# A transformer block on eight cores: the first stage in another order, with other loads first

### What is the reference?

```python
h = rmsnorm(x, norm1_g[l])
p = h @ w_in[l]
q, k, v, f_logit, u, sv, gates = jnp.split(p, splits, axis=-1)
logf = jax.nn.log_sigmoid((f_logit + b_f[l]).astype(jnp.float32))
y_a = forgetting_attention(q.reshape(heads), k.reshape(heads), v.reshape(heads), logf)
y_b = spatial_gating(jax.nn.gelu(u), jax.nn.gelu(sv), ln_v_g[l], ln_v_b[l],
                     w_sgu[l], b_sgu[l]) @ w_b[l]
...
def rmsnorm(x, g):
    xf = x.astype(jnp.float32)
    y = xf * lax.rsqrt(jnp.mean(xf * xf, axis=-1, keepdims=True) + EPS)
    return (y * g.astype(jnp.float32)).astype(x.dtype)
```

### What does the change do?

The list of items is new, and so are the order of the chunks and of the loads. Chunks 4, 5 and 6 come first. The U weights are issued directly after the SV weights, these after the first quarter of x instead of the third, and the second chunk's x after the first half of the U weights. The SV blocks of the second chunk are computed from x times the norm's gain, without the token's factor; that factor comes from 32 matmuls of one column (token_sums), and goes into the scale of the GELU that empties the bank. The first twelve units use six banks, and the first seven SV blocks have a buffer each. The items w48 and w20 are gone; w6 is there.

```diff
-CHUNKS = [4, 5, 0, 1, 6, 2, 7, 3]
-OWN_POS = [0, 1, 4, 6]
+CHUNKS = [4, 5, 6, 0, 1, 2, 7, 3]
+OWN_POS = [0, 1, 2, 6]
 STAGE1 = """
-w16 x0.0 x0.1 n0 w20 s0 s1 s2 s3 r0 c0 x1.0 x1.1 c1 c2 w48 n1 u0 x2.0 u1 x2.1 u2 u3 s4 c3 bias n2 s5 m0 x3.0 s6 x3.1
-f1 s7 u4 n3 m1 x4.0 u5 u6 x4.1 f0 v0 u7 r1 v2 f2 n4 x5.0 m2 x5.1 v3 v1 c4 f3 n5 x6.0 x6.1 c5 m3 q1 k3 v4 n6 s8 m4 u8
-u9 m5 x7.0 x7.1 c6 s9 s10 f4 f6 n7 c7 u10 k6 v5 f5 q4 u11 f7 z s11 u12 cum r2 u13 off v7 c8 c9 s12 s13 m6 u14 a0 c10
-a1 c11 s14 s15 r3 a2 m7 v6 a3 k0 a4 a5 m8 k1 a6 a7 k7 a8 a9 c12 m9 a10 a11 k4 c13 q0 c14 c15 m10 m11 u15 k2 m12 m13 k5
-score q6 m14 m15
+w16 x0.0 x0.1 n0 w6 G0 s0 s1 s2 s3 x1.0 U0 u0 u1 u2 u3 x1.1 G4 g1 r0 n1 t1 f0 U4 s4 s5 s6 c0 s7 c1 u4 u5 x2.0
+u6 u7 x2.1 bias m0 v0 m1 c2 c3 v1 f1 r1 n2 k1 m2 q1 m3 c4 c5 x3.0 s8 m4 s9 m5 x3.1 s10 c6 c7 s11 m6 u8 u9 m7 u10 u11 f2
+r2 n3 x4.0 v2 c8 x4.1 v3 f3 n4 x5.0 k3 k2 x5.1 v4 f4 n5 x6.0 q2 c9 x6.1 v5 f5 k4 n6 x7.0 u12 x7.1 u13 s12 n7 f6 v6 k6 f7
+z s13 u14 cum off v7 c10 s14 c11 u15 a0 a1 s15 r3 a2 k0 a3 a4 m8 a5 k5 a6 a7 k7 a8 c12 a9 m9 a10 a11 c13 q0 c14 c15
+m10 m11 m12 m13 score q6 m14 m15
 """
...
-    unit_bank = lambda item: 2 + unit_no[item] % 4
+    bank_of = lambda n: 2 + n % 6 if n < 12 else 2 + n % 4
...
 bias and mix (TensorE):
+                w.wait_ge(a_unit, 12)
...
+            def token_sums(pos):
+
+                w.wait_ge(a_sq, 8)
+                for b in range(4):
+                    c0 = 784 + 4 * pos + b
+                    for kc in range(8):
+                        ins = e.matmul(pss[:, c0:c0 + 1], sq[:, kc * 512 + b * 128:kc * 512 + (b + 1) * 128], onesb[:, 0:1], start=kc == 0, stop=kc == 7)
+                ins.then_inc(p_tok, 1)
...
+            def sv_group(first):
 
                 for kc in range(8):
                     w.wait_ge(d_WSV[kc // 4], 16)
-                    w.wait_ge(v_h, kc + 1)
-                    for blk in range(4):
-                        ins = e.matmul(ps(unit_bank(("s", blk))), hch(4, kc, blk * 128, 128), WSV[:, kc * 512:(kc + 1) * 512], start=kc == 0, stop=kc == 7)
+                    w.wait_ge(v_xg if first else v_h, kc + 1)
+                    for b in range(4):
+                        item = ("s", first + b)
+                        w.wait_ge(a_unit, bank_free(item))
+                        ins = e.matmul(ps(unit_bank(item)), xg[:, kc * 512 + b * 128:kc * 512 + (b + 1) * 128] if first else hch(4, kc, b * 128, 128), WSV[:, kc * 512:(kc + 1) * 512],
+                                       start=kc == 0, stop=kc == 7)
+                        if kc == 7:
+                            ins.then_inc(p_unit, 1)
+
+            def u_group(first, n):
+
+                I = first // 4
+                for kc in range(8):
+                    w.wait_ge(d_WU[kc // 4], 16)
+                    w.wait_ge(v_h, 8 * OWN_POS[I] + kc + 1)
+                    for cc in range(n):
+                        item = ("u", first + cc)
+                        w.wait_ge(a_unit, bank_free(item))
+                        ins = e.matmul(ps(unit_bank(item)), WU[:, kc * 512 + cc * 128:kc * 512 + (cc + 1) * 128], hch(4 + I, kc), start=kc == 0, stop=kc == 7)
                         if kc == 7:
                             ins.then_inc(p_unit, 1)
...
 ScalarE:
+            def token_rstd(pos):
+                sl = slice(4 * pos, 4 * pos + 4)
+                w.wait_ge(p_tok, 1)
+                e.activation(out=tokT[:, sl], in_=pss[:, 784 + 4 * pos:788 + 4 * pos], func=AF.Ln, scale=1.0, bias=epsT[:, 0:1]).then_inc(a_tln, 1)
+                w.wait_ge(a_tln, 1)
+                e.activation(out=rtok[:, sl], in_=tokT[:, sl], func=AF.Exp, scale=-0.5).then_inc(a_tok, 1)
...
+                    by_token = 4 <= item[1] < 8
+                    w.wait_ge(a_tok, 1 if by_token else 0)
+                    e.activation(out=g32[g32_slot(item[1])][:], in_=ps(bank), func=AF.Gelu, scale=rtok[:, item[1]:item[1] + 1] if by_token else 1.0).then_inc(a_unit, 1)
...
 VectorE:
+            def xg_piece(pos, kc):
+                w.wait_ge(d_xq[4 * pos + kc // 2], 16)
+                w.wait_ge(d_gains, 16)
+                e.tensor_scalar(xg[:, kc * 512:(kc + 1) * 512], xbuf[2 * pos + kc // 4][:, kc % 4 * 512:(kc % 4 + 1) * 512], g1(kc), None, ALU.mult, ALU.bypass).then_inc(v_xg, 1)
...
 GpSimd, loads:
-            w.wait_ge(d_xq[2], 16)
+            w.wait_ge(d_xq[0], 16)
             for i in range(2):
                 load(WSV[:, i * 2048:(i + 1) * 2048], wproj_d[1, :, i * 2048:(i + 1) * 2048], d_WSV[i])
-            w.wait_ge(d_x[2], 16)
             for i in range(2):
                 load(WU[:, i * 2048:(i + 1) * 2048], wproj_d[0, :, i * 2048:(i + 1) * 2048], d_WU[i])
+            w.wait_ge(d_xq[5], 16)
+            load(wf[:], wf_d[:, :], d_wf)
             load(wsTb[:], wsT_d[:, :], d_wsTb)
...
+            w.wait_ge(d_x[4], 16)
+            for j in range(3):
+                load(Wp[0][j][:], wpair_d[0, j], d_Wp[0][j])
+            load(identb[:], cst_d[:, 0:128], d_identb)
...
 SyncE, loads:
             xload(0)
             xload(1)
-            w.wait_ge(d_WSV[0], 16)
+            w.wait_ge(d_WU[0], 16)
             xload(2)
             xload(3)
+            xload(4)
+            e.dma_start(out=lng[:], in_=lnv_d[0:1, :].broadcast_to([128, 512])).then_inc(d_lng, 16)
+            xload(5)
             e.dma_start(out=bsT[:], in_=bsgu_d[:, :]).then_inc(d_bsT, 16)
             e.dma_start(out=lnbT[:], in_=lnbT_d[:, :]).then_inc(d_lnbT, 16)
-            e.dma_start(out=lng[:], in_=lnv_d[0:1, :].broadcast_to([128, 512])).then_inc(d_lng, 16)
-            w.wait_ge(d_WU[0], 16)
-            xload(4)
-            xload(5)
             xload(6)
             xload(7)
             xload(8)
```

More of the change, by code:

```diff
@@ L50, in wait_ge @@
             self.seen[sem.name] = value
-CHUNKS = [4, 5, 0, 1, 6, 2, 7, 3]
-OWN_POS = [0, 1, 4, 6]
+CHUNKS = [4, 5, 6, 0, 1, 2, 7, 3]
+OWN_POS = [0, 1, 2, 6]
 STAGE1 = """
-w16 x0.0 x0.1 n0 w20 s0 s1 s2 s3 r0 c0 x1.0 x1.1 c1 c2 w48 n1 u0 x2.0 u1 x2.1 u2 u3 s4 c3 bias n2 s5 m0 x3.0 s6 x3.1
-f1 s7 u4 n3 m1 x4.0 u5 u6 x4.1 f0 v0 u7 r1 v2 f2 n4 x5.0 m2 x5.1 v3 v1 c4 f3 n5 x6.0 x6.1 c5 m3 q1 k3 v4 n6 s8 m4 u8
-u9 m5 x7.0 x7.1 c6 s9 s10 f4 f6 n7 c7 u10 k6 v5 f5 q4 u11 f7 z s11 u12 cum r2 u13 off v7 c8 c9 s12 s13 m6 u14 a0 c10
-a1 c11 s14 s15 r3 a2 m7 v6 a3 k0 a4 a5 m8 k1 a6 a7 k7 a8 a9 c12 m9 a10 a11 k4 c13 q0 c14 c15 m10 m11 u15 k2 m12 m13 k5
-score q6 m14 m15
+w16 x0.0 x0.1 n0 w6 G0 s0 s1 s2 s3 x1.0 U0 u0 u1 u2 u3 x1.1 G4 g1 r0 n1 t1 f0 U4 s4 s5 s6 c0 s7 c1 u4 u5 x2.0
[3 more added lines that the diff above has]
+m10 m11 m12 m13 score q6 m14 m15
 """
-KINDS = {"w": "warm", "x": "sq", "n": "n", "k": "k", "v": "v", "q": "q", "f": "f", "u": "u", "s": "s", "r": "rsv", "c": "ctr", "m": "mix", "a": "aug"}
+KINDS = {"w": "warm", "g": "xg", "t": "tok", "G": "svgroup", "U": "ugroup", "x": "sq", "n": "n", "k": "k", "v": "v", "q": "q", "f": "f", "u": "u", "s": "s", "r": "rsv", "c": "ctr", "m": "mix", "a": "aug"}
 def stage1_order():
@@ L145, in v_units_for, with unit_bank, bank_free @@
         return max(unit_no[("v", CHUNKS.index(c + h))] for c in range(I + 1) for h in (0, 4)) + 1
-    unit_bank = lambda item: 2 + unit_no[item] % 4
+    bank_of = lambda n: 2 + n % 6 if n < 12 else 2 + n % 4
+    def unit_bank(item):
+        return bank_of(unit_no[item])
+    def bank_free(item):
+        n = unit_no[item]
+        return max([m + 1 for m in range(n) if bank_of(m) == bank_of(n)] + [0])
+    g32_slot = lambda blk: blk if blk < 7 else (blk - 7) % 4
+    g32_free = lambda blk: 0 if blk < 7 else max(m + 1 for m in range(blk) if g32_slot(m) == g32_slot(blk))
     groups = attention_groups()
@@ L215, in build @@
         rc4 = [palloc("rc4%d" % i, 4, F32) for i in range(2)]
+        tokT = palloc("tokT", 8, F32)
+        rtok = palloc("rtok", 8, F32)
         st6 = [palloc("st6%d" % i, 8, F32) for i in range(2)]
@@ L243, in build @@
         sq = at("sq", 8 * 512, BF16, OFF_C1 + 24 * KB)
-        g32 = [at("g32_%d" % i, 512, F32, OFF_YN + 2 * KB * i) for i in range(4)]
+        xg = at("xg", 8 * 512, BF16, OFF_C0)
+        g32 = [at("g32_%d" % i, 512, F32, OFF_YN + 2 * KB * i if i < 4 else OFF_W + 6 * KB + 2 * KB * (i - 4)) for i in range(7)]
         stmp = [at("stmp%d" % i, 512, F32, OFF_PT + 2 * KB * (i + 1)) for i in range(2)] + [at("stmp%d" % (2 + i), 512, F32, OFF_B + 2 * KB * i) for i in range(2)]
@@ L319, in build @@
         d_x = [sem("d_x%d" % i) for i in range(5)]
-        d_xq = [sem("d_xq%d" % i) for i in range(4)]
+        d_xq = [sem("d_xq%d" % i) for i in range(8)]
         d_gone = sem("d_gone")
@@ L329, in build @@
         d_out = [sem("d_out%d" % i) for i in range(8)]
+        p_tok, a_tln, a_tok, v_xg = [sem(n) for n in ("p_tok", "a_tln", "a_tok", "v_xg")]
         p_norm, p_unit, p_f, p_cum, p_tot, p_off, p_bias, p_aug, p_mix, p_s, p_pv, p_fill, p_turn = [
@@ L355, in norm1 @@
                 for kc in range(8):
```

(70 more changed lines are left out.)

### What does the profiler show before the change?

One profiled execution on the slowest core, in us unless ns is written; L12 is line 12 of the kernel. 1 busy time (PEld: TensorE's weight loads), 2 busy tenths in 40 slices (PEclk: granted clock), 3 DMA queues, 4 the chain that ended last, 5 costly groups with the idle time before them and its releaser, 6 DMA issues.

```text
span 1143.1 us, 22827 instructions; the slowest of 8 cores (1136.6 to 1143.1 us)
## 1 busy us (share of the span) xinstructions
PE 1111.7 (97%) x8233; PEld 578.0 (51%) x8233; DVE 475.2 (42%) x741; ACT 562.4 (49%) x743; POOL 348.5 (30%) x426
## 2 busy tenths in 40 slices
PE   7899999999999999999999999999999999999995
PEld 3365546666666665544444444444444444444442
DVE  2488553333333322152222475334444444331556
ACT  3798688888888889942222343111111111113433
POOL 0214342011011021052222565333333333336663
PEclk9999999999999999999999999999999999999998
DMA  7975021020010040066000643211222221121124
GB/s 180 243 229 116 2 55 21 2 35 2 2 35 2 2 79 7 1 117 134 1 1 1 158 147 74 38 37 37 38 38 38 38 38 38 38 41 33 66 79 153
DMA packets 19948, 68.36 MB, mean 60 GB/s; under 512 B 3056, under 2 KB 3216, under 8 KB 15632
## 3 DMA queue, kind: packets, MB, share of 16 engines
q0 software_dynamic: 6736, 31.51, 15.5%
q1 hardware_dynamic: 12816, 35.36, 9.8%
q10 hardware_dynamic: 288, 0.03, 0.0%
HBM read 89.27 MB, written 8.98 MB: 86 GB/s over the span
## 4 chain that ended last, share of the span: by engine, by line
PE 85%; DMA 5%; DVE 3%; ACT 3%; issue 2%; POOL 1%; DVEq 0%; POOLq 0%; SPq 0%; ACTq 0%
PE pss L683 19%; PE pss L702 18%; PE pss L470 10%; PE pss L370 6%; PE pss L532 6%; PE pss L667 5%; PE pss L367 4%; PE pss L629 4%; PE pss L624 4%; PE pss L588 2%; PE pss L583 2%; PE pss L556 2%; DMA xbuf<-xprev 2%; DMA xbuf<-xown 1%; DVE hprev L909 1%
## 5 line engine op out<-in xcount | busy, mean ns | idle before, releaser
L1109 DVE TENSOR_TENSOR x1T<-pss,x1T 128x512 f32<-128x512 f32 x224 | 154.6, 691 | 251.6 <-PE pss L702 229.5
L781 ACT ACTIVATE PT<-pss 128x1024 bf16<-128x1024 f32 x224 | 225.1, 1024 | 37.6 <-PE pss L470 25.7
L880 ACT ACTIVATE rl<-pss 128x512 f32<-128x512 f32 x128 | 76.4, 597 | 305.1 <-PE pss L683 302.3
L702 PE MATMUL pss<-aT,fdn 128*128 128x512 bf16 x1024 | 225.7, 379 | 0.3 <-POOL aT L1233 0.3
L683 PE MATMUL pss<-h2T,fup 128*128 128x512 bf16 x1024 | 225.7, 379 | 0.0
L1233 POOL TENSOR_TENSOR aT<-rl 128x512 bf16<-128x512 f32 x128 | 133.7, 1046 | 206.9 <-ACT rl L880 206.9
L702 PEld LDWEIGHTS pss<-aT,fdn 128*128 128x128 bf16 x1024 | 100.1, 98 | 121.4 <-issue 0.8
L683 PEld LDWEIGHTS pss<-h2T,fup 128*128 128x128 bf16 x1024 | 100.2, 98 | 120.8
L532 PEld LDWEIGHTS pss<-V,PT 128*128 128x128 bf16 x2176 | 107.1, 97 | 63.0 <-issue 4.5
L1181 POOL TENSOR_SCALAR_AFFINE_SELECT PT<-PT 128x128 bf16<-128x128 bf16 x128 | 37.2, 295 | 276.6 <-ACT PT L781 244.6
L532 PE MATMUL pss<-V,PT 128*128 128x65 bf16 x2176 | 118.3, 193 | 2.7 <-POOL PT L1181 1.6
(11 more groups left out here) (159 smaller groups left out, 1237.8 us busy)
## 6 DMA issues: line engine op xcount, KB each, us to landing
xbuf<-xprev SPq DMA_DIRECT2D x8, 1024.0 KB, 9.3
xres<-xown SPq DMA_DIRECT2D x32, 256.0 KB, 5.7
fup<-w_up POOLq DMA_DIRECT2D x8, 1024.0 KB, 8.1
fdn<-w_down POOLq DMA_DIRECT2D x8, 1024.0 KB, 8.6
out<-ostg SPq DMA_DIRECT2D x32, 256.0 KB, 2.1
xbuf<-xown SPq DMA_DIRECT2D x6, 1024.0 KB, 7.1
Wb<-wmrg POOLq DMA_DIRECT2D x8, 768.0 KB, 14.0
Wp<-wpair POOLq DMA_DIRECT2D x12, 256.0 KB, 8.3
```

Source lines behind the costliest of these rows:

```text
L702: ins = e.matmul(ps(4 + dc % 4), fdn[e8 % 2][:, fc * 1024 + dc * 128:fc * 1024 + (dc + 1) * 128], aT[n % 4][:, fc * 512:(fc + 1) * 512], s ...
L781: e.activation(out=PT[k % 4][:, :], in_=ps(sb, 2), func=AF.Exp, scale=0.125).then_inc(a_e, 1)
L880: e.activation(out=rl[n % 2][:, fc * 512:(fc + 1) * 512], in_=ps(fc), func=AF.Relu, scale=1.0).then_inc(a_rl, 1)
L1109: e.tensor_tensor(xsl(dc, I), ps(4 + dc % 4), xsl(dc, I), ALU.add).then_inc(v_dn, 1)
```

### What were the times without the change?

| what | value |
|---|---|
| time, median of 2 runs (the two) | 1156.2 us (1143.16 and 1169.24) |
| profiled execution: its time, its span | 1144.7 us, 1143.1 us |
| spans of the eight cores | 1136.6 to 1143.1 us |
| TensorE (PE) busy, share of the span | 1111.7 us, 97% |
| PE busy in 0 to 10, 10 to 20, 30 to 40, 50 to 60 us | 6.33, 7.12, 8.96, 7.58 us |
| PE busy on zeros (84 matmuls, line 485) | 21.7 us |
| share of the DMA engines in 0 to 10, 10 to 20, 20 to 30, 30 to 40 us | 0.59, 0.64, 0.96, 1.01 |
| ScalarE busy in 50 to 60, 60 to 70, 70 to 80 us | 9.85, 9.07, 9.20 us |

### What was expected?

It took TensorE's path as the bound, with few pauses from 40 us on. From 1143.2 us: minus 11.3, plus 0.8, minus 1, plus 4, about 1136 us, between 1127 and 1150, with 0.92 chance within 2%.

### Did it help?

New time over old: 1.033, so slower.

The change made the kernel slower: 1182.4 us (median of 9 runs), 1.033 times the kernel before, with a 95% interval of 1.0312 to 1.0349. Some executions of these kernels are longer by 2% or more, with the cores of a die at a lower granted clock; times and ratios from here on are medians of the others, the fast runs, so the kernel before stands at 1144.81 us and not at 1156.2. The profiled execution took 1183.4 us with a span of 1181.8 us, 38.7 us more than before.

What follows compares the result with a forecast made beforehand.

Steps and rivals of the forecast that it cites:

- some 11 us of waiting at the front: TensorE, between the first chunk's SV and U blocks: about 11.3 us of waiting, ending with the gating weights, fillable with real work.
- all of it lies on TensorE's path: Filling the front's hole shortens the whole kernel, minus 11.3 us, as TensorE has few pauses from 40 us on.
- starting the SV weights earlier gives 1 us: At the front: issuing the SV weights earlier may take 1 us off the time.
- token sums cost 0.8 us: TensorE, added work: 32 matmuls of one column, plus 0.8 us, judged from the forget unit's 32 of eight columns.
- eleven more units and the rest, 22 us, ahead of the last norm: Eleven projection units, two mixes, two forget units, about 22 us, move that norm from 106.89 to near 116 us.
- the chain behind the last norm would run in 40 us, at 4 us of new idle time: Last norm to first exponential: some 40 us instead of 53, with about 32 us of TensorE cover; 4 us idle charged.
- The other side that I named: Last chain stays 53 us after 116: first exponential at 169 us, 9 us late, time 1152 us; no separate chance given.

### Why was the prediction wrong?

The main cause of the loss of 37.6 us (1182.4 against 1144.8) is the new order of the item list behind the first 45 us. With the new front kept and the old order put back behind it, the kernel took 1143.98 us, 0.9992 times the kernel before (0.998 to 1.0003); with the old front and the new order it took 1185.35 us. Which chunk comes third has no part in it by itself: with chunks 4, 5, 6 first and the old list, 1144.3 us.

How the order does it, as far as the traces show: all engines walk one list, each in order, so a unit that stands ahead of a norm delays it, and a norm delays everything that its chunk feeds. The new list has 28 units ahead of the fourth chunk's norm, the old one 13, and that norm came at 96.7 us instead of 65.5. Until then TensorE had units to do, but no x buffer came free, and the DMA engines rested (share 0.02 from 80 to 100 us, before 0.64). Then the norms came one behind the other with little between them to cover, each behind the forget unit of the chunk before. The shortest turn took 10.1 us, of which 5.4 us is VectorE writing the normalised pieces, and the four from the fourth norm to the last took 51.6 us (before: 41.4). The forget sums, which need the forget logits of every chunk, came at 161.1 us instead of 119.1. From them to the first scores it is 35.6 us (39.5 before), so the scores came 38.1 us late, and the span grew by 38.7 us.

Step by step:

- That some 11 us of waiting at the front could be filled with real work: right. Twelve units were done at 40.7 us, where the kernel before was about to begin its fifth. The wait did not end with the U weights, as I had it: their first half had landed at 38.3 us, and the first U block still stood behind the second chunk's norm until 40.5.
- That "all of it lies on TensorE's path", so that 11.3 us come off the time: wrong, and the first failure. With the front alone the hole was filled, the forget sums still came at 119.5 us, against 119.1, and nothing came off. Most of TensorE's lead was taken back between 40 and 60 us, where it waited for ScalarE and ran at a clock of 0.74. That TensorE had few pauses behind 40 us did not mean that it alone set the pace. ScalarE was nearly full beside it: with the front alone it was busy for 18.8 and 18.7 us of the two stretches of 20 us from 60 to 100, and the chain of that run goes through its squares; in the kernel before it was busy for 18.3 and 17.7. The last load of x, which needs a buffer that a norm frees, landed at 102.3 us with the front alone and at 101.9 in the kernel before, and the last norm waits for it.
- That starting the SV weights earlier gives 1 us: the SV blocks began 2.8 us earlier (17.31 instead of 20.11), but this is part of the same lead, of which nothing was left.
- That token sums cost 0.8 us: they took 0.94 us.
- That eleven more units and the rest, 22 us, ahead of the last norm would have it ready near 116 us: the direction is right, the size wrong by 32 us; it was ready at 148.3. Eleven units and two mixes more is what the lists hold, but not two forget units: both have six there. I had added up TensorE's work only, at full clock and without waits. Of the 41.4 us by which this norm was late, 31.2 were there at the fourth, ahead of which the heap of fifteen more units stood; the other 10.2 came behind it, though the new list has four units fewer there (11 against 15). The chain from one norm to the next, over ScalarE and VectorE and back, was not in the sum.
- That the chain behind the last norm would run in 40 us, at 4 us of new idle time: to the first exponential it took 49.6 us, and TensorE's idle time grew by 26 us in all. Before it was 54.2 us and not 53: the row at 159.83 that I read as the first exponential is ScalarE loading its function table, and the exponential starts at 161.13.
- The other side that I named, a last chain that does not shrink, came nearer, as it shrank by 4.6 us only, but with the norm at 148 us and not at 116; hence 1182 us and not 1152.

The strongest rival for the rest was the clock. TensorE's same work took 25.4 us longer, at a granted clock that fell to 0.72 of 2.4 GHz (a mix of the two levels) from 120 to 140 us, where it ran four short matmuls at a time and waited for VectorE between them. With matmuls on ones filling the waits, the clock was 0.99 again, and the kernel took 1176.76 us. So holding the clock gave back 5.6 us of the 37.6, less than a quarter of the 25.4; as the filler also lengthened one step between norms by 1.7 us, the clock alone may be worth somewhat more. The rest of the slower work was hidden in waits. The Trainium skill, "TensorE: Matmul & The Clock Gate", section HAM oscillation, tells of a kernel whose bursts of matmuls are shorter than the waits between them, and in which each burst starts at half the clock. This trace shows the clock falling too, although the waits between its short bursts were the shorter part (0.28 us, against bursts of 0.38). That section counts the whole of the extra busy time as cost; here the measurement decides, and most of it cost nothing.

What stays open is how the 37.6 us divide between the two faults of the order, norms too late and too many units ahead of the forget sums. Two other orders that moved the norms ahead, but kept the 43 units ahead of the sums, where the old list has 35, took 1170.0 and 1169.8 us. Eight units at 1.73 us (the step between units in the trace of before) would be 14 us by estimate, about half of what was still missing; the other half would be waits that these lists made themselves. A run with the norms early and the sums early at once was not made. Open too is how much of the lead at the front went to the clock of 0.74 between 40 and 60 us, and how much to ScalarE: the front alone was not run with its clock held.

### What carries over to other kernels?

Work that fills a hole on the busiest engine is a gain only if that engine sets the pace behind it; look for a recurrence (a chain of steps that repeats, each turn waiting for the one before) that crosses engines, here x load, squares, norm, normalised pieces, buffer free, and ask whether the filled hole moves it. Where engines walk one list in order, spread the work that needs nothing between the steps of that recurrence, and put the head of the longest fixed tail (here the forget sums) as early as its inputs allow; the two together are what these runs suggest, not what one of them showed. When a lower clock shows up beside new pauses, hold it up with filler before taking it for the cause.

### What did the runs show that I had not expected?

A lead of some 12 us of TensorE's work disappeared without any trace in the total, most of it within the next 20 us: 1143.98 us with the front alone, against 1145.26 us of the kernel before in the same comparison. And the time from the forget sums to the first scores was 34.6 to 39.5 us in all eight traces, with 8 or 16 units of TensorE work left beside it. Eight cores in dense matmuls showed a mean granted clock of 0.993 to 0.996 in the profiled execution of the kernel before.
